# C and short-convolution inputs as plain fp32 products, SiLU as one activation, inverse roots on GpSimd

## What was changed

- C, SCC and SCX are multiplied as plain fp32: raw weights (`w_win`, a ring of 3, loaded separately) times an fp32 slice of u (`u_win`), one matmul per block of 128 instead of two fp32r ones. These 24 units leave the rings of split weights.
- ScalarE copies the slice of u in the head, eight copies of 128x132; VectorE masks its halo.
- The taps of C and of the short convolution read the PSUM bank directly, and the bank is free only after the last tap.
- SiLU is one ScalarE activation in place; before, it was a Tanh on ScalarE and a multiply-add on VectorE, with halved parameters.
- Inverse roots are taken on GpSimd, a multiply-add and a power of -0.5; before, they were a square root on ScalarE and a reciprocal on VectorE.
- The ring of gate-modulation rows has 2 slots instead of 3, one of its jobs comes later, and the rows for the last layer norm are loaded just ahead of the output weights.

```diff
-MOD_RING = 3
+MOD_RING = 2
+WIN_RING = 3
...
-                elif kind in ("C", "SCC", "SCX"):
-
-                    bank, s = o_bank(o), n % RING
-                    wait_lo(pe, n)
+                elif kind in WINDOWS:
+
+                    bank, w = o_bank(o), win_count(job)
+                    pe.wait_ge(win_in[w % WIN_RING], 16 * (w // WIN_RING + 1))
+                    if w == 0:
+                        pe.wait_ge(uwin_ready, 1)
                     for k in range(KT):
-                        f = slice(P * k, P * (k + 1))
-                        mm(bank[:, 0:2 * WIN], w_hi[:, s, f], u2[:, :, k, OWN - HALO:SEQ], start=k == 0, stop=False)
-                        last = mm(bank[:, 0:WIN], w_lo[:, s, f], u2[:, 0, k, OWN - HALO:SEQ], start=False, stop=k == KT - 1)
-                    last.then_inc(used, 1)
+                        last = mm(bank[:, 0:WIN], w_win[:, w % WIN_RING, P * k:P * (k + 1)], u_win[:, k, :],
+                                  start=k == 0, stop=k == KT - 1)
+                    last.then_inc(win_used, 1)
...
                 elif kind == "conv":
                     act.wait_ge(conv_s, 3 * (i + 1))
-                    if i:
-                        act.wait_ge(silu_s, i)
-                    a_.activation(th[:], cv[:, i % CV, :], ACT.Tanh).then_inc(tanh_s, 1)
+                    a_.activation(cv[:, i % CV, :], cv[:, i % CV, :], ACT.Silu).then_inc(silu_s, 1)
...
-                elif kind == "silu":
-                    tile = cv[:, i % CV, :]
-                    dve.wait_ge(conv_s, 3 * (i + 1))
-                    dve.wait_ge(tanh_s, i + 1)
-                    v.scalar_tensor_tensor(out=tile, in0=th[:], scalar=1.0, in1=tile, op0=ALU.add, op1=ALU.mult
-                                           ).then_inc(silu_s, 1)
...
+            def inverse_root(out, var, scale, eps, root, done):
+
+                roots[0] += 1
+                g_.tensor_scalar(ms[:, 0:root], var, scale, eps, ALU.mult, ALU.add).then_inc(var_s, 1)
+                pool.wait_ge(var_s, roots[0])
+                g_.tensor_tensor(out, ms[:, 0:root], mhalf[:, 0:root], ALU.pow).then_inc(done, 1)
...
             pool.wait_ge(par_in_s, 16)
+            x_rstd(0)
             for n in range(2):
                 split_lo(n)
+            x_rstd(1)
...
+            root_at = {unit[("WA", 2 * g)]: g for g in range(GROUPS - 2)}
+            root_at[unit[("WA", 2 * GROUPS - 3)]] = GROUPS - 2
+            root_at[unit[("WA", 2 * GROUPS - 1)]] = GROUPS - 1
             for n in range(2, n_units):
                 if not lo_by_vector(n) and n not in whole_units:
                     split_lo(n)
+                if n in root_at:
+                    y_root(root_at[n])
...
                 if n in gt_at:
                     load_gate_bias()
-                if n == unit[("GT", 3)]:
-                    sp.wait_ge(gate_s, KT + 1)
+                if n == unit[("WO", 0)]:
+                    wait_o_read(sp, ofill[("GT", 0)])
+                    sp.dma_start(x_own[:], x[OWN:SEQ, :]).then_inc(late_in, 16)
                     for dst, r0 in ((lng_b, R_LNG), (lnb_b, R_LNB)):
```

More of the change, by code:

```diff
@@ L90, in schedule @@
     }
-    gate_mods = {5: (0, 1), 8: (2, 3), 11: (4, 5), 14: (6, 7, 8)}
+    gate_mods = {5: (0, 1), 8: (2, 3), 11: (4, 5), 14: (6, 7), 17: (8,)}
     between = {16: [("qT", 0)], 19: [("gate", 0)], 22: [("qT", 1)]}
[L93 to L96, removed]
+    jobs = [("first", 0), ("lo", ("P", 2, 0)), ("tap", 0), ("tap", 1),
[3 rows of a table added]
     for i in range(3, 3 * GROUPS - 1):
@@ L109, in schedule @@
     return jobs
-N_UNITS = {"first": 2, "P": 1, "C": 1, "SCC": 1, "SCX": 1, "Z": 4, "SG": 4, "SB": 4, "GT": 4,
+WINDOWS = ("C", "SCC", "SCX")
+N_UNITS = {"first": 2, "P": 1, "Z": 4, "SG": 4, "SB": 4, "GT": 4,
            "WB": 2, "WA": 1, "WO": 2}
@@ L142, in conv_tile, with build @@
     return 16 + g if r == 0 else 2 * g + r - 1
-def build(nc, x, par_in, rows_in, w_mod, w_mod_gate, w_dt, w_units, out):
+def build(nc, x, par_in, rows_in, w_mod, w_mod_gate, w_dt, w_units, w_windows, out):
     jobs = schedule()
@@ L180, in build @@
     w_lo = place("w_lo", [P, RING, 1024], F32R)
+    w_win = place("w_win", [P, WIN_RING, 1024])
+    u_win = place("u_win", [P, KT, WIN])
+    cv_at = top[0]
     cv = place("cv", [P, CV, SEQ])
-    th_at = top[0]
-    th = place("th", [P, SEQ])
     bt_at = top[0]
@@ L219, in build @@
     dt_raw = place("dt_raw", [2 * HEADS, SEQ], at=xw_at + 3072)
-    uf = place("uf", [P, 2, HALF], at=th_at)
+    uf = place("uf", [P, 2, HALF], at=cv_at)
     st = place("st", [P, GW])
@@ L237, in build @@
     par = place("par", [P, N_PAR])
-    half_w = place("half_w", [P, B_MOD])
+    mhalf = place("mhalf", [P, CH])
+    ms = place("ms", [P, CH])
     heads_row = place("heads_row", [P, 3 * HEADS])
@@ L241, in build @@
     dt_m = place("dt_m", [P, CH, HEADS])
-    a_t = place("a_t", [P, CH, HEADS])
+    a_t = place("a_t", [P, CH, HEADS], at=small_at + 9 * 1024)
     a_hi = place("a_hi", [P, HEADS], F32R)
@@ L264, in build @@
     mb = place("mb", [P, D], at=u_at + 24576)
+    x_own = place("x_own", [P, D], at=u_at + 8192)
+    lng_b = place("lng_b", [P, D], at=u_at + 20480)
+    lnb_b = place("lnb_b", [P, D], at=u_at + 28672)
     pair = [nc.alloc_psum_tensor(f"pair{k}", [P, SEQ], F32) for k in range(2)]
@@ L287, in build @@
     raw_in = [S(f"raw_in{k}") for k in range(RAW + TAIL_RAW)]
+    win_in, win_used = [S(f"win_in{k}") for k in range(WIN_RING)], S("windows_multiplied")
+    uwin_s, uwin_ready = S("u_window_copied"), S("u_window_masked")
     hi_done, lo_pool, lo_vec = S("hi_done"), S("lo_by_pool"), S("lo_by_vector")
@@ L313, in build @@
     GT_ORDER = [i for kind, i in jobs if kind == "GT"]
-    win_jobs = [job for job in jobs if job[0] in ("C", "SCC", "SCX")]
+    win_jobs = [job for job in jobs if job[0] in WINDOWS]
     win_count = win_jobs.index
-    own_tanhs = [job for job in jobs if job[0] in ("C", "Z", "SG")]
-    tanh_jobs = [job for job in jobs if job[0] in ("Z", "SG", "GT")]
-    scx_before = {job: sum(k == "SCX" for k, _ in jobs[:n]) for n, job in enumerate(jobs)}
     tail = unit[("WA", 2 * GROUPS - 3)]
@@ L351, in wait_used, with wait_window @@
         eng.wait_ge(used, last_unit(job) + 1)
+    def wait_window(eng, job):
+        eng.wait_ge(win_used, win_count(job) + 1)
     def wait_t(eng, t):
@@ L442, in _, with load_window @@
                          ).then_inc(heads_in, 16)
+            def load_window(job):
+                k = win_count(job)
+                if k >= WIN_RING:
+                    sp.wait_ge(win_used, k - WIN_RING + 1)
+                sp.dma_start(w_win[:, k % WIN_RING, :], w_windows[k]).then_inc(win_in[k % WIN_RING], 16)
             gt_loaded = [0]
@@ L461, in _ @@
             gt_at = {unit[("GT", b)]: b for b in GT_ORDER}
+            win_at = {}
+            for k, job in enumerate(win_jobs):
+                slot_free = unit[win_jobs[k - WIN_RING]] + RING if k >= WIN_RING else 0
+                win_at.setdefault(max(unit[job], slot_free), []).append(job)
             for n in range(2, n_units):
@@ L471, in _ @@
                                      ).then_inc(late_in, 16)
-                if n == unit[("WO", 0)]:
-                    wait_o_read(sp, ofill[("GT", 0)])
-                    sp.dma_start(x_own[:], x[OWN:SEQ, :]).then_inc(late_in, 16)
+                for job in win_at.get(n, []):
+                    load_window(job)
                 load_unit(n)
@@ L498, in split_hi @@
                     a_.copy(hi_unit(n), raw_unit(n)).then_inc(hi_done, 1)
[L500 to L503, removed]
             def normalise(c):
-                act.wait_ge(rstd_s, 2 * (c // (CH // 2)) + 2)
+                act.wait_ge(rstd_s, c // (CH // 2) + 1)
                 a_.activation(xt[:, c, :], xt[:, c, :], ACT.Identity, bias=shift_x[:, c:c + 1],
@@ L517, in u_fill @@
                     wait_u_lo(act, u_order[p - 2])
+                    if u_order[p - 2] % 2:
+                        act.wait_ge(uwin_s, sum(m % 2 for m in u_order[:p - 1]))
                 a_.activation(uf[:, p % 2, :], x_bank(f), ACT.Identity, bias=shift[:, kt:kt + 1],
@@ L521, in u_fill @@
                 a_.copy(u2[:, 0, kt, HALF * t:HALF * (t + 1)], uf[:, p % 2, :]).then_inc(uhi_s, 1)
-            act.wait_ge(consts, 2)
-            x_deviation(0)
+                if t:
+                    a_.copy(u_win[:, kt, :], uf[:, p % 2, HALF - WIN:HALF]).then_inc(uwin_s, 1)
             for c in range(CH // 2):
@@ L544, in _ @@
                 t, o = tfill[job], ofill[job]
-                if kind in N_UNITS and kind not in ("first", "C", "SCC", "SCX"):
+                if kind in N_UNITS and kind != "first":
                     split_hi(unit[job] + N_UNITS[kind] - 1 + AHEAD)
@@ L559, in _ @@
                     wait_used(act, ("first", 0) if i < 2 else ("P", i))
+                    if i == 0:
+                        act.wait_ge(uwin_s, KT)
                     if i >= CV:
@@ L594, in _ @@
```

(119 more changed lines are left out.)

64 lines of the change are left out of this document (19 added, 45 removed), and 3 rows, old and new, of the table jobs.

## What the kernel has to compute

```python
u = layer_norm(x) * (1 + scale) + shift
proj = u @ w_in
z, xbc, dt_raw, sc_b, sc_c, sc_x, sc_g = split(proj)
xbc = silu(causal_depthwise_conv(xbc, conv_w, conv_b))   # 4 taps
xs, bm, cm = split(xbc)                                  # x, B and C of the scan
y = ssd_scan(xs * dt, dt * a, bm, cm) + d_skip * xs
y = y * silu(z)
y = y * rsqrt(mean(y * y, per group) + eps) * norm_w
y_a = y @ w_a
v = causal_depthwise_conv(sc_c * sc_x, conv_sc_w)        # 3 taps
y_b = (silu(sc_g) * sc_b * v) @ w_b
g_a, g_b = split(sigmoid(u @ w_gate + b_gate))
out = layer_norm(alpha * x + gate * ((g_a * y_a + g_b * y_b) @ w_out), ln_g, ln_b)
```

## Baseline

| | us |
|---|---|
| time, median of 3 runs (569.86 to 573.5) | 570.17 |
| the profiled execution's own time | 570.34 |
| its span, first to last instruction of the slowest core | 568.5 |
| TensorE busy (92% of the span) | 524.0 |
| GpSimd busy (65%) | 368.7 |
| of that, low parts of weights, L675, 420 + 12 steps | 325.9 |
| VectorE busy (60%) | 340.2 |
| ScalarE busy (46%) | 259.0 |
| of that, high parts of weights, L498, 109 + 3 casts | 115.0 |
| window products, L1236 and L1237, as recorded | 47.2 + 43.0 |

### Profiler output for the unedited kernel

How to read it: one execution, slowest core, us unless ns; L and a number is a source line. 1 busy time by engine, 2 the same in 40 slices (tenths; PEclk the granted TensorE clock), 3 DMA queues, 4 the chain that set the end, 5 groups by cost and what they waited for, 6 DMA issues and landing times.

```text
span 568.5 us, 7320 instructions; the slowest of 8 cores (561.0 to 568.5 us)
## 1 busy us (share of the span) xinstructions
PE 524.0 (92%) x2588; PEld 429.5 (76%) x2588; DVE 340.2 (60%) x477; ACT 259.0 (46%) x346; POOL 368.7 (65%) x488
## 2 busy tenths in 40 slices
PE   0388999999999999997999999999999999998994
PEld 0366869888888888886887888888888888886541
DVE  4899577862665275673565467657273636637535
ACT  1646666445354554623455346343733464355120
POOL 1537534878688878947887279738954797595210
PEclk9998999999999999999899999999999999999998
DMA  8995051565425553429437152734431445339680
GB/s 249 342 341 161 7 179 26 159 186 184 150 64 180 162 181 118 148 75 235 155 112 221 45 173 82 193 122 149 141 119 55 168 118 195 96 111 270 198 273 37
DMA packets 25190, 87.81 MB, mean 154 GB/s; under 512 B 2753, under 2 KB 3009, under 8 KB 24130
## 3 DMA queue, kind: packets, MB, share of 16 engines
q1 hardware_dynamic: 25154, 87.35, 49.0%
HBM read 86.81 MB, written 0.52 MB: 154 GB/s over the span
## 4 chain that ended last, share of the span: by engine, by line
PE 72%; DVE 9%; DMA 8%; POOL 4%; ACT 3%; issue 2%; SPq 1%; DVEq 0%; ACTq 0%
PE pair L1085 13%; PE pair L1087 13%; PE pair L1086 13%; PE ow L1236 5%; PE tb L1269 4%; PE ow L1085 4%; PE ow L1087 3%; PE ow L1086 3%; PE ow L1110 3%; POOL w_lo L675 3%; DMA xt<-x 3%; DVE acc_m L741 3%; PE tb L1227 3%; DMA raw<-w_units 3%; DVE cv L859 2%
## 5 line engine op out<-in xcount | busy, mean ns | idle before, releaser
L675 POOL TENSOR_TENSOR w_lo<-raw,w_hi 128x256 fp32r<-128x256 f32 x420 | 316.2, 790 | 141.3 <-ACT w_hi L498 141.2
L1085 PE MATMUL pair<-u,w_hi 128*128 128x512 f32 x384 | 156.0, 406 | 7.7 <-issue 4.0
L1087 PE MATMUL pair<-u,w_lo 128*128 128x512 f32 x384 | 152.4, 397 | 0.0
L1086 PE MATMUL pair<-u,w_hi 128*128 128x512 f32 x384 | 151.9, 396 | 0.0
L498 ACT CAST w_hi<-raw 128x1024 fp32r<-128x1024 f32 x109 | 111.9, 1047 | 67.2 <-DMA raw<-w_units 66.1
L859 DVE SCALAR_TENSOR_TENSOR cv<-pair,half_w,cv 128x1023 f32<-128x1023 f32 (+2 forms) x72 | 92.1, 1279 | 11.0 <-ACT cv L564 9.3
L1085 PEld LDWEIGHTS pair<-u,w_hi 128*128 128x128 f32 x384 | 73.5, 192 | 23.8 <-issue 6.5
L1087 PEld LDWEIGHTS pair<-u,w_lo 128*128 128x128 f32 x384 | 73.3, 191 | 15.9
L1086 PEld LDWEIGHTS pair<-u,w_hi 128*128 128x128 f32 x384 | 73.6, 192 | 14.6 <-issue 0.2
L573 ACT ACTIVATE th<-cv 128x1024 f32<-128x1024 f32 x24 | 25.4, 1060 | 76.3 <-DVE cv L859 74.6
L892 DVE TENSOR_TENSOR xw<-tb,wdec 128x512 f32<-128x512 f32 x32 | 20.8, 686 | 54.0 <-PE tb L1227 54.0
(11 more groups left out here) (182 smaller groups left out, 687.5 us busy)
## 6 DMA issues: line engine op xcount, KB each, us to landing
raw<-w_units SPq DMA_DIRECT2D x116, 512.0 KB, 3.6
w_sc<-w_mod SPq DMA_DIRECT2D x8, 1024.0 KB, 24.5
raw_tail<-w_units SPq DMA_DIRECT2D x12, 512.0 KB, 7.4
xt<-x SPq DMA_DIRECT2D x8, 512.0 KB, 12.3
wm<-w_mod_gate SPq DMA_DIRECT2D x8, 512.0 KB, 7.2
bg_row<-rows SPq DMA_DIRECT2D x3, 256.0 KB, 5.4
lng_b<-rows SPq DMA_DIRECT2D x1, 512.0 KB, 8.1
lnb_b<-rows SPq DMA_DIRECT2D x1, 512.0 KB, 9.1
```

Of the source, the lines that this page charges most:

```text
L675: last = g_.tensor_tensor(lo_unit(n)[:, j, cs], raw_unit(n)[:, j, cs], hi_unit(n)[:, j, cs], ALU.subtract)
L1085: mm(bank, s_hi, m_hi, start=start, stop=False)
L1086: mm(bank, s_hi, m_lo, start=False, stop=False)
L1087: return mm(bank, s_lo, m_hi, start=False, stop=stop)
```

## Forecast, written ahead of the run

TensorE was taken to bound the middle of the kernel. The terms -1.4 - 4 - 1 + 2 + 1 = -3.4 us, rounded with some smaller waits also gone, gave 566 us, range 559 to 573.

## Timing with the edit

Change in run time: +1.4%.

The changed kernel took 580.25 us (median of 6 runs) against 570.26 us before. A program on all eight cores sometimes runs with one die at a lower clock; two of the six did, and ratios here leave such runs out on both sides; the other four took 576.8 to 581.9 us. The ratio is 1.0145, 95% interval 1.0106 to 1.0185: slower by about 8 us. The span of the profiled execution's slowest core went from 568.5 to 579.9 us.

The account below looks back on a forecast made before the run.

Parts of the forecast that it names:

- Most of the 4.6 us of TensorE's idle time in the middle will go: From 120 to 300 us: without 24 units' casts and GpSimd subtractions, most of TensorE's 4.6 us standing goes, 4 us gained.
- SiLU as one activation saves perhaps 1 us: In each tile: a VectorE step goes, off the path except in the tail; perhaps 1 us gained.
- The second root on GpSimd costs about 2 us in the head: Two splits of u move under the modulation sums, slowing two VectorE steps from 0.77 to 1.87 us; about 2 us lost.
- The last root loses about 1 us in the tail: In the tail: saves a 1.28 us table load but stands behind a weight split on GpSimd; about 1 us lost.
- The windows give back 24 x 0.1 us, less 1 us for changes of format: At 24 window products: plain fp32 takes 1.77 us, not 1.87; 2.4 us back, less 1 us for number formats.
- The rival for a slower kernel: At 24 windows: VectorE's taps hold banks, TensorE waits about 0.5 us each; 584 us; slower by over 1% given 0.14.

## Looking back

### Why the prediction was wrong

The kernel got 1.45% slower, 580.25 us, where 566 was forecast and 573 was the upper bound. **The main cause is two costs of about equal size, 0.9% each: a load queue that stands at the wrong place, and ScalarE's table loads for SiLU.** Loading the gate-modulation rows (weights that are added up for the output gate) one tile later in the load queue, and nothing else, brought the ratio to the kernel before from 1.0145 to 1.0056. Putting Tanh in the place of SiLU, in a kernel that only serves to time this, so that the table loads fall from 25 to 3, brought it to 1.0054. Both together gave 0.9975. The prediction had neither.

- **Most of the 4.6 us of TensorE's idle time in the middle will go: 4 us.** This is the step that failed first. The relief of GpSimd was real: between 120 and 300 us TensorE's busy time on the slowest core rose from 175.4 to 179.1 of 180 us. It was given back behind that: between 300 and 500 us it fell from 199.0 to 194.3 of 200. With 24 units out of the rings of weights, the load queue came about 13 us earlier to a pair of modulation rows that had to wait for VectorE, with every later weight unit behind them. (The ring of these rows, cut from three slots to two, has an estimated 1.3 us of that wait of 4.2 us; no run changed the ring or the 24 units alone.) One late unit held ScalarE's cast, the cast held an exponential, and that held TensorE for 4.8 us (1.8 to 3.9 on the other cores; 0.8 to 1.9 before the change), after which, on five of the eight cores, a window product at the lower clock took up to 3.52 us instead of 1.80. With the rows later, TensorE is busy 379.3 of 380 us from 120 to 500, on that run's slowest core, and from the first to the seventh state product the cores need 344.1 us instead of 347.7: most of the expected gain is there.
- **SiLU as one activation saves perhaps 1 us.** Wrong in sign. The VectorE step it removes was off the path but for one wait of at most 1.6 us in the tail, as said; but SiLU and Exp take turns on ScalarE, and each turn is a table load of 1.28 us. The forecast counted such a load only where one was saved and had no term for new ones. Tanh and Exp needed none between them before. The change raised the count from 19 to 25, and moved them: between a tile's tap and the copies for dt in the head stand two instead of one (5.03 us from the tap to the copy, 3.59 before, 2.17 with Tanh), and every group's exponential of the decays has one ahead of it, where six of eight had one before. The runs price all the loads together, not each place. The Trainium skill, page "ScalarE: Activation LUTs", section "Table sets: the hidden batching unit", puts exp and tanh into one set and advises to batch calls by set; this trace agrees, with 3 loads left once every SiLU is a Tanh.
- **The second root on GpSimd costs about 2 us in the head, since two splits of u then slow two of the modulation sums' steps on VectorE.** Right in size, and right that two splits of u on GpSimd would slow two steps of VectorE by about 1 us each; but they are not the steps that were named. In the modulation sums nine steps take over 1.4 us on every core, before as after. The two that are slowed stand ahead of the sums: shift_x, the product of mean and root (1.21 us on every core; 0.16 to 0.77 before), and the second of two normalisations of x (1.77 instead of 0.80). The root itself is later too: from the last statistics of x to the end of shift_x it is 2.63 us, where it was 1.05 in the mean of the cores. The dt product starts 2.1 us later. Putting all roots back on ScalarE won this back in the head, but the ratio stayed at 1.0132: with SiLU in place the square root then brings more table loads (34). With Tanh in place, and the rows later, it was worth 2.5 us in the mean of the eight cores.
- **The last root loses about 1 us in the tail.** Right in size: from the last state product to the mix of the two branches the cores need 21.9 us instead of 20.7, and 20.8 with the roots back on ScalarE. The root starts at 551.17 us, right behind a weight split of 2.77 us on GpSimd, though its sum was ready at 548.65.
- **The windows give back 24 x 0.1 us, less 1 us for changes of format.** The 0.1 was about right: a window takes 1.80 us, from 204.00 to 205.80, and took 1.87. No row shows the 1 us for changes of format by itself.
- **The rival for a slower kernel: TensorE waits about 0.5 us for a bank at each window.** It did not happen. Bank waits on TensorE come to 1.2 us in all on the slowest core, at one weight product and not at a window. The time ended on the slower side by another road.

The sum also took for granted that a wait costs its own length. On the profiled core the three stops of 2 to 5 us (ahead of the transposes of dt, at 301.6 us, and ahead of the mix's transposes) were each followed by matmuls at the lower clock: the granted clock is 0.66, 0.50 and 0.58 in the microseconds behind them. What stays open is the end: from the mix to the end the cores need 24.4 us before and 25.0 to 25.7 in the changed kernel and all its variants, and no run isolates that.

### What to carry to other kernels

When work leaves a ring of buffers, list what else goes through the queue that fills it: everything behind moves forward in time, and a load that waits for a slow consumer then blocks the loads behind it. Before a function is exchanged for a fused one, count the table loads by place, above all where the engine's next instruction releases the bottleneck; a saved step on an idle engine doesn't pay for one load on the path. A wait of a few microseconds of TensorE can also cost slow matmuls behind it, as it did on five of the eight cores here.

### What the runs showed of the hardware

- A power of -0.5 on GpSimd takes 1.02 to 1.05 us for 4 values a partition and 0.54 for one, in each of eight groups; the multiply-add before it takes 0.19. The last one, for the layer norm at the end, took 0.93 and 0.75.
- GpSimd's subtractions hold VectorE's small steps. After the change, shift_x (4 values a partition) took 1.21 us with a GpSimd subtraction running at the same time, and 0.16 in the first half, where none ran. On every core it ended 0.02 us after the subtraction did; before, where it met the end of one, it took 0.28 to 0.77 us and ended 0.02 us after it too (two lines of the timeline of the kernel after, all engines):

```profile
31.60 1.26 POOL L388 TENSOR_TENSOR u<-uf,u 128x512 fp32r<-128x512 f32 x1
...
31.67 1.21 DVE L736 SCALAR_TENSOR_TENSOR shift_x<-mv,rstd 128x4 f32<-128x4 f32 x1 [1.42 <-POOL rstd L677]
```

- A table load costs 1.28 us here and no more: SiLU ends at 86.60 us, the load runs from 86.62 to 87.90, and the next activation starts at 87.91. The Trainium skill, page "ScalarE: Activation LUTs", section "What ACT_TABLE_LOAD costs", gives 1283 ns as well, and adds a drain of about 1380 ns. These rows do not show the drain; the measurement decides.
